# Twenty of the 24 up-projection tiles in fp32r: three passes over split operands, each 128-row block as two 64-row halves of the array

## The chip, the cores and the metric

The program runs on all eight cores of one Trainium2 chip, the same instructions on each with other data. The metric is the device time of one execution, in microseconds of the slowest core. Each core has TensorE (PE in the profile; PEld is its weight load), VectorE (DVE), ScalarE (ACT), GpSimd (POOL) and SyncE (SP), which here only starts transfers.

## The reference, cut to what matters

One layer of a streaming encoder, all in float32. The change lies in the gated feed-forward block at its end:

```python
D_MODEL, D_FF, FFN_CONV = 1024, 3 * 1024, 3
...
h2 = rms_norm(x, norm_g[2])
gate, val = jnp.split(h2 @ w_up, 2, axis=-1)
gate_c, ffn_conv_new = causal_dwconv(gate, ffn_conv_h, ffn_conv_w, ffn_conv_b)
f = (jax.nn.gelu(gate_c) * val) @ w_down
x = x + rms_norm(f, norm_g[3])
```

Each core has 128 rows of the prompt, two rows ahead of them (for the convolution) and 16 rows of a running stream: `N` = 146 columns for the gate, `NY` = 144 for the value. The activations are held with channels on partitions, so these 146 or 144 rows are the moving columns of every matmul of this block.

## The kernel before, in words

`encoder_step` writes out one program for each engine. In order of time it has the first norm and the input projection, the recurrent block, the two attentions, the output projection, the second norm, and then the feed-forward block that the change touches. The input projection already splits its operands: a float32 value is the sum of a high part (a copy rounded to fp32r) and a low part (the value less that copy), and three passes, `PASSES` = high by high, low weight by high activation, high weight by low activation, are summed in PSUM (`channels`, L1277; `tokens`, L1290; `first_pass`, L1336). Its weights are split by `split_hi` on ACT (L520) and `split_lo` on DVE (L813), and all its matmuls stream 256 to 392 columns. `head_scores` (L1402) computes the attention scores of two heads at a time in plain float32: head h has its 64 channels on partitions 0 to 63 or 64 to 127, so two matmuls with 64 rows each, issued one after the other, use the two halves of the array and write two banks.

The feed-forward block has FT = 24 tiles of 128 channels. For tile j the 1 MB unit of `wup` holds gate weights (side 0) and value weights (side 1), each as KD = 8 blocks of 128 by 128. `up(j)` runs 16 float32 matmuls of full height, gate and value, into one bank of `UP_BANKS`; in the trace each float32 matmul is two weight loads and two matmuls, so a tile is 32 of each. `down(j)` multiplies the tile's result `f` by 8 blocks of `wdn`, 16 of each in the trace. The order on TensorE is up(0), up(1), a sum for the norm, and from j = 2 on up(j), down(j-2), then the last two downs:

```python
for j in range(2, FT):
    up(j)
    down(j - 2)
```

The matmuls run on x1 times the norm's gain; the inverse root of the norm is multiplied in afterwards. On DVE, the loop over j waits for `up_done`, takes gate (L1216, L1217) and value (L1224) out of PSUM times that inverse, convolves in three steps (L1218, L1220, L1222), waits for ACT's gelu (L762), and multiplies (L1228, L1229), which releases `f_ready`. `up(j)` waits for `f_ready` of tile j-3, since it writes that tile's bank. SP loads `wup` into a ring of six buffers (`direct`, of which two are called `raw`), each reload waiting for `up_done` of the tile that had the buffer, and `wdn` into a ring of eight. No planner is at work: each engine's order is the order written.

Of the kernel before, what the change touches and what calls it, by code (L numbers as in the profile page):

```python
# [20 lines left out]
F32 = mybir.dt.float32  # L21
F32R = mybir.dt.float32r
# [5 lines left out]
P = 128  # L28
# [69 lines left out]
NDIRECT = NWO + FT  # L98
RING, DOWN_RING = 6, 8
UP_BANKS = (4, 3, 2)  # L100
BV_TILES = [(0, 3), (3, 3), (6, 1)]


# [24 lines left out]
class Chain:  # L128


    def __init__(self, eng, sem):
        self.eng, self.sem, self.n = eng, sem, 0

    def __call__(self, ins):
        self.n += 1
        ins.then_inc(self.sem, 1)
        self.eng.wait_ge(self.sem, self.n)


def encoder_step(nc, i, o):  # L140
    with ExitStack() as ctx:
        def sb(name, shape, dt=F32, stack=ctx):
            return stack.enter_context(nc.sbuf_tensor(name, shape, dt))

        def sem(name):
            return ctx.enter_context(nc.semaphore(name))
# [11 lines left out]
        cum_s = sb("cum_s", [H, SKW])  # L158
        logf = sb("logf", [P, 9, H])
        lru_state = sb("lru_state", [P, LT, 8])  # L160
        raw = [sb(f"raw{k}", [P, SLOT]) for k in range(2)]

        with ExitStack() as s:
# [16 lines left out]
        with ExitStack() as s:  # L180
            sb("before_h_own", [P, 2 * KD * 384], F32, s)
            h_own = sb("h_own", [P, KD, N], F32, s)
        kt_f = sb("kt_f", [P, 2, T])
        kt_b = sb("kt_b", [P, 2, BKW])
        v_f = sb("v_f", [P, 9, DH])
# [19 lines left out]
        with ExitStack() as s:  # L205
            x_own = sb("x_own", [P, KD, N], F32, s)
            with ExitStack() as b:
                band_bias = sb("band_bias", [P, H, BANDW], F32, b)
                band_mask = sb("band_mask", [P, BANDW], F32, b)
                bias_x = sb("bias_x", [72, BANDW], F32, b)  # L210
                mask_x = sb("mask_x", [72, BANDW], F32, b)
                probs = [sb(f"probs{k}", [P, SEQ], F32, b) for k in range(4)]
                probs_t = [sb(f"probs_t{k}", [P, KD, FH + OWN], F32, b) for k in range(2)]
                turned_x = [sb(f"turned_x{k}", [P, HALO_T + 8 * NFB], F32, b) for k in range(2)]
            with ExitStack() as b:
                sq = sb("sq", [P, KD, N], F32, b)
                mix_g = sb("mix_g", [P, KD, N], F32, b)
                x_own_g = sb("x_own_g", [P, KD, N], F32, b)
                tmp = sb("tmp", [P, KD, N], F32, b)
                x1 = sb("x1", [P, KD, N], F32, b)  # L220
                x1_g = sb("x1_g", [P, KD, N], F32, b)
                root = sb("root", [P, N], F32, b)
                ssum = sb("ssum", [P, 3, N], F32, b)
                inv = [sb(f"inverse{k}", [P, N], F32, b) for k in range(2)]
                gate_pad = sb("gate_pad", [P, FT, FPAD], F32, b)
                conv = [sb(f"conv{k}", [P, N], F32, b) for k in range(3)]
                val = [sb(f"val{k}", [P, N], F32, b) for k in range(2)]
                f = [sb(f"f{k}", [P, NY], F32, b) for k in range(3)]
                ffn_state = sb("ffn_state", [P, FT, 2 * FH], F32, b)
        sb("region_h", [P, 2 * KD * T])  # L230

# [46 lines left out]
        inverse_ready, y_ready_pool = sem("inverse_ready"), sem("y_ready_pool")  # L278
        x1_ready, x1_g_ready, tmp_ready = sem("x1_ready"), sem("x1_g_ready"), sem("tmp_ready")
        mix_g_ready, x_own_g_ready = sem("mix_g_ready"), sem("x_own_g_ready")  # L280
        up_done, conv_f_ready = sem("up_done"), sem("conv_f_ready")
        gelu_ready, f_ready = sem("gelu_ready"), sem("f_ready")
        y_ready, stored = sem("y_ready"), sem("stored")
# [55 lines left out]
        def mixed_of(d):  # L339

            return PS[:, LAST_MIX_BANK, 0:N] if d == KD - 1 else regions(MIX_BANKS, N)(d)

        MEAN_BANK = (3, 0, 0)
        BANKS3 = [(0, 3), (3, 3), (6, 2)]
# [166 lines left out]
        def _(act):  # L511
# [245 lines left out]
            load_table(ACT.Gelu_apprx_tanh)  # L757


            for j in range(FT):  # L760
                act.wait_ge(conv_f_ready, j + 1)
                act.activation(conv[j % 3][:, :], conv[j % 3][:, :], ACT.Gelu_apprx_tanh).then_inc(gelu_ready, 1)  # L762


            load_table(ACT.Sqrt)
# [22 lines left out]
        def _(dve):  # L788
# [415 lines left out]
            invert(1, N)  # L1204


            for j in range(FT):
                dve.wait_ge(up_done, j + 1)
                ps = PS[:, UP_BANKS[j % 3], :]
                g, c, v = gate_pad[:, j, :], conv[j % 3], val[j % 2]  # L1210
# [17 lines left out]
                dve.tensor_tensor(f[j % 3][:, 0:OWN], c[:, 0:OWN], v[:, 0:OWN], ALU.mult)  # L1228
                dve.tensor_tensor(f[j % 3][:, OWN:NY], c[:, N - TS:N], v[:, OWN:NY], ALU.mult).then_inc(f_ready, 1)  # L1229


            sum_tiles(2, NY)
            invert(2, NY)
# [4 lines left out]
        def _(pe):  # L1238
# [368 lines left out]
            def up(j):  # L1607
# [21 lines left out]
                                     start=j > 0 and side == 0 and k == 0, stop=k == KD - 1, skip_group_check=True)  # L1629
                last.then_inc(up_done, 1)  # L1630

            def down(j):
                pe.wait_ge(dn_loaded[j % DOWN_RING], 16 * (j // DOWN_RING + 1))
                pe.wait_ge(f_ready, j + 1)
                for d in range(KD):
                    last = pe.matmul(down_of(d), dn[j % DOWN_RING][:, d * P:(d + 1) * P], f[j % 3][:, :],  # L1636
                                     start=j == 0 and d % 3 == 0, stop=j == FT - 1, skip_group_check=True)
                    if j == FT - 1:
                        last.then_inc(mlp_out, 1)
                if j < FT - 1:  # L1640
                    last.then_inc(down_done, 1)
# [2 lines left out]
            up(1)  # L1644
            mean_of_sums(1, N, 3).then_inc(mean_ready, 1)
            for j in range(2, FT):
                up(j)
                down(j - 2)
            down(FT - 2)
            down(FT - 1)  # L1650
# [140 lines left out]
```

## Time and profile before

| | us |
|---|---|
| median of three runs | 398.22 |
| the three runs | 395.18, 398.62, 398.22 |
| the profiled execution, its device time | 399.78 |
| its span on core 7, the slowest | 398.0 |
| spans of the eight cores | 389.7 to 398.0 |
| PE busy, weight loads busy | 365.9 (92%), 341.8 (86%) |
| DVE, ACT, POOL busy | 202.2, 146.1, 14.0 |

The table is to be read against the profiled execution: its rows add up to the span of 398.0 us, 1.8 us less than the device time of the same execution, which is 1.6 us over the median. Busy time of PE counts from a matmul's start to its modelled end, so two overlapping matmuls are counted once, and the mean duration of one (286 ns) is a latency and not the distance at which they follow each other.

### The profile page before, as it was taken

The page shows a single profiled execution, that of the slowest core. Times are in us where ns is not written, and L with a number is a line of the kernel's source. Part 1 is how long each engine was busy: PE and PEld are TensorE (multiplying, and loading weights), DVE is VectorE, ACT ScalarE, POOL GpSimd, SP SyncE. Part 2 cuts the span into 40 slices and gives each one's busy share as a digit, 9 for nine tenths or more (in the row PEclk, how much of TensorE's full clock was granted, in tenths as well). Part 3 has the DMA queues.
Part 4 walks back from the last instruction along what each step waited for, and adds up shares of the span by engine and source line. Part 5 has one row for each costly group of instructions (what it writes and reads, how often), then busy time and mean ns, then how long its engine had stood idle before and what let it go on. Part 6 is the DMA issues. An engine that isn't in the chain of part 4 may idle for free.

```text
span 398.0 us, 6745 instructions; the slowest of 8 cores (389.7 to 398.0 us)
## 1 busy us (share of the span) xinstructions
PE 365.9 (92%) x2821; PEld 341.8 (86%) x2821; DVE 202.2 (51%) x501; ACT 146.1 (37%) x257; POOL 14.0 (4%) x22
## 2 busy tenths in 40 slices
PE   1899999999999989999669999999999999999991
PEld 1889998998998978598457899899999999999991
DVE  2699777293597292801624435844334324324334
ACT  2495534867924868141613552300000000000032
POOL 0000000000000000010071000000000000000002
PEclk9999999999999999999969999999999999999997
DMA  7992025002301402650999528676778877730001
GB/s 163 297 340 90 17 93 213 2 0 107 107 1 56 156 3 83 233 212 20 310 329 349 187 58 366 222 248 243 292 231 272 292 273 252 281 148 2 2 5 59
DMA packets 14789, 65.80 MB, mean 165 GB/s; under 512 B 1936, under 2 KB 3732, under 8 KB 9768
## 3 DMA queue, kind: packets, MB, share of 16 engines
q1 hardware_dynamic: 14760, 65.38, 47.9%
q8 instruction: 22, 0.36, 0.4%
q14 instruction: 7, 0.06, 0.0%
HBM read 63.88 MB, written 1.50 MB: 164 GB/s over the span
## 4 chain that ended last, share of the span: by engine, by line
PE 80%; ACT 6%; DVE 4%; DMA 4%; issue 3%; SPq 1%; POOL 1%; DVEq 0%; ACTq 0%; POOLq 0%
PE PS L1628 22%; PE PS L1277 13%; PE PS L1290 12%; PE PS L1636 12%; PE PS L1336 4%; PE PS L1542 3%; DMA x_in<-in_x 3%; PE PS L1440 2%; PE PS L1259 2%; PE PS L1457 1%; PE PS L1487 1%; PE PS L1402 1%; PE PS L1350 1%; PE PS L1519 1%; DMA cache_v<-in_cvf 1%
## 5 line engine op out<-in xcount | busy, mean ns | idle before, releaser
L1628 PE MATMUL PS<-x_g,direct 128*128 128x144 f32 (+1 forms) x496 | 63.9, 286 | 0.0
L1628 PEld LDWEIGHTS PS<-x_g,direct 128*128 128x128 f32 x496 | 62.3, 189 | 0.1
L762 ACT ACTIVATE conv<-conv 128x146 f32<-128x146 f32 x24 | 7.8, 326 | 121.5 <-DVE conv L1222 121.5
L1636 PE MATMUL PS<-f,dn 128*128 128x144 f32 x384 | 50.7, 286 | 0.9 <-DVE f L1229 0.9
L1636 PEld LDWEIGHTS PS<-f,dn 128*128 128x128 f32 x384 | 48.5, 190 | 1.1 <-issue 1.1
L1216 DVE TENSOR_TENSOR gate_pad<-PS,inverse 128x130 f32<-128x130 f32 x23 | 6.8, 293 | 71.8 <-PE PS L1628 71.8
L1628 PE MATMUL PS<-x_g,raw 128*128 128x146 f32 (+1 forms) x256 | 32.9, 286 | 0.0
L1628 PEld LDWEIGHTS PS<-x_g,raw 128*128 128x128 f32 x256 | 32.2, 189 | 0.0
L629 ACT ACTIVATE gate_r<-PS,par 64x348 f32<-64x348 f32 x24 | 13.1, 547 | 29.3 <-PE PS L1259 27.1
L1277 PE MATMUL PS<-h_lo,w_hi 128*128 128x384 f32 (+1 forms) x128 | 22.3, 328 | 0.0
L1277 PEld LDWEIGHTS PS<-h_lo,w_hi 128*128 128x128 f32 x128 | 20.9, 188 | 1.6 <-issue 1.6
L1277 PE MATMUL PS<-h_hi,w_hi 128*128 128x384 f32 (+1 forms) x128 | 22.3, 328 | 0.0
L1277 PEld LDWEIGHTS PS<-h_hi,w_lo 128*128 128x128 f32 x128 | 20.9, 188 | 1.6 <-issue 1.6
L1277 PE MATMUL PS<-h_hi,w_lo 128*128 128x384 f32 (+1 forms) x128 | 22.2, 328 | 0.0
L1277 PEld LDWEIGHTS PS<-h_hi,w_hi 128*128 128x128 f32 x128 | 20.8, 188 | 0.6 <-issue 0.5
L1336 PE MATMUL PS<-h_hi,w_hi 128*128 128x384 f32 (+1 forms) x48 | 10.7, 361 | 10.6 <-ACT h_hi L536 10.6
L1336 PEld LDWEIGHTS PS<-h_hi,w_hi 128*128 128x128 f32 x48 | 8.2, 207 | 12.1 <-issue 10.4
L1290 PE MATMUL PS<-w_hi,h_hi 128*128 128x260 f32 (+1 forms) x128 | 18.3, 285 | 0.0
L1290 PEld LDWEIGHTS PS<-w_hi,h_hi 128*128 128x128 f32 x128 | 16.3, 188 | 2.2 <-issue 2.2
L1290 PE MATMUL PS<-w_lo,h_hi 128*128 128x260 f32 (+1 forms) x128 | 17.8, 282 | 0.0
L1290 PE MATMUL PS<-w_hi,h_lo 128*128 128x260 f32 (+1 forms) x128 | 17.8, 281 | 0.0
L536 ACT ACTIVATE h_hi<-x_in,par 128x384 fp32r<-128x384 f32 (+1 forms) x24 | 12.1, 573 | 11.7 <-DMA x_in<-in_x 11.7
(216 smaller groups left out, 582.6 us busy)
## 6 DMA issues: line engine op xcount, KB each, us to landing
direct<-in_wup SPq DMA_DIRECT2D x16, 1024.0 KB, 7.3
dn<-in_wdn SPq DMA_DIRECT2D x24, 512.0 KB, 6.7
raw<-in_win SPq DMA_DIRECT2D x8, 1024.0 KB, 6.0
raw<-in_wup SPq DMA_DIRECT2D x8, 1024.0 KB, 6.8
raw<-in_wo SPq DMA_DIRECT2D x2, 1024.0 KB, 8.3
cum_all<-cum_dram SPq DMA_DIRECT2D x1, 2048.0 KB, 9.9
direct<-in_wo SPq DMA_DIRECT2D x2, 1024.0 KB, 14.4
x_in<-in_x SPq DMA_DIRECT2D x4, 384.0 KB, 9.2
```

What stands on the lines that cost most here:

```text
L536: act.activation(h_hi[:, k, c0:c0 + w], x_group(g)[:, k, :], ACT.Copy, scale=par[:, G0 + k:G0 + k + 1]).then_inc(h_hi_ready, 1)
L629: last = act.activation(dst[rows, cols], PS[src, bank, 0:LC], ACT.Sigmoid, bias=par[rows, bias + j:bias + j + 1])
L762: act.activation(conv[j % 3][:, :], conv[j % 3][:, :], ACT.Gelu_apprx_tanh).then_inc(gelu_ready, 1)
L1216: dve.tensor_tensor(g[:, 0:FH + OWN], gate[:, 0:FH + OWN], inv[1][:, 0:FH + OWN], ALU.mult)
L1259: last = pe.matmul(PS[out, bank, 0:LC], gate_w[lower, gate, j, lower], xconvs[j % 2][lower, LC * c:LC * (c + 1)], start=True, stop=True)
L1277: last = pe.matmul(out, weight(u, wp)[:, k, t * P:(t + 1) * P], halves[ap][:, k, cols], start=(m == 0 and k == 0), stop=(m == 2 and k == K ...
L1290: last = pe.matmul(out, halves[ap][:, k, cols], weight(u, wp)[:, k, 0:width], start=(m == 0 and k == 0), stop=(m == 2 and k == KD - 1))
L1336: last = pe.matmul(PS[:, 3 * t + g, 0:w], weight(0, wp)[:, k, t * P:(t + 1) * P], halves[ap][:, k, c0:c0 + w], start=(m, k) == (0, 0), sto ...
L1440: last = pe.matmul(flat[rows, cols], lhs, rhs, start=start, stop=stop, skip_group_check=True)
L1542: last = pe.matmul(mixed_of(d), w[:, k, (d % 2) * P:(d % 2 + 1) * P], mix[:, k, :], start=(d % 3 == 0 or d == KD - 1) and k == BY_LRU[0], ...
L1628: last = pe.matmul(ps[:, side * N:N + side * NY], w[:, side, k, :], x1_g[:, k, cols], start=j > 0 and side == 0 and k == 0, stop=k == KD - ...
L1636: last = pe.matmul(down_of(d), dn[j % DOWN_RING][:, d * P:(d + 1) * P], f[j % 3][:, :], start=j == 0 and d % 3 == 0, stop=j == FT - 1, ski ...
```

## The change

Tiles 0 to 3 stay as they are. From tile 4 (`WHOLE`) on, `up_halves(j)` takes the place of `up(j)`: the normalised activations are computed once (`h2`, in `sq`) and split into `h2_hi` and `h2_lo`; each tile's weights are split by ACT (a copy of 2048 columns to `up_hi`, a ring of three over the old key buffers) and by DVE (the difference, in place over the weights, in two instructions of 1024 columns); three passes of 16 blocks run, and each block is two fp32r matmuls, of partitions 0 to 63 into one bank and of 64 to 127 into another. ACT copies the first bank to SBUF (`up_copy`), DVE adds the second to it. DVE's work on a tile is reordered: product(j-1) and the two halves of the split of tile j+2 stand between the convolution's steps.

```diff
+WHOLE = 4
+UP_PAIRS = ((0, 1), (4, 3))
+HI_RING = 3
...
+        def up_copy(j):
+            return q[:, 2 * (j % 2):2 * (j % 2) + 2, :].rearrange("p t c -> p (t c)")[:, 0:N + NY]
...
+            def split_up_hi(j):
+
+                r = NWO + j
+                if j == WHOLE:
+                    act.wait_ge(stored, 16 * 6)
+                elif j - WHOLE >= HI_RING:
+                    act.wait_ge(up_done, j - HI_RING + 1)
+                act.wait_ge(direct_loaded[r % RING], 16 * (r // RING + 1))
+                act.activation(up_hi[j % HI_RING][:, :], direct[r % RING][:, 0:UNIT], ACT.Copy).then_inc(up_hi_ready, 1)
+
             for j in range(FT):
+                if WHOLE <= j + 2 < FT:
+                    split_up_hi(j + 2)
+                if j >= WHOLE:
+                    act.wait_ge(up_done, j + 1)
+                    if j >= WHOLE + 2:
+                        act.wait_ge(up_taken, j - WHOLE - 1)
+                    act.activation(up_copy(j), PS[:, UP_PAIRS[j % 2][0], 0:N + NY], ACT.Copy).then_inc(up_copied, 1)
                 act.wait_ge(conv_f_ready, j + 1)
                 act.activation(conv[j % 3][:, :], conv[j % 3][:, :], ACT.Gelu_apprx_tanh).then_inc(gelu_ready, 1)
+                if j == 0:
+                    act.wait_ge(h2_ready, 1)
+                    act.activation(h2_hi[:, :, :], sq[:, :, :], ACT.Copy).then_inc(h2_hi_ready, 1)
...
+            def split_up_lo(j, half):
+
+                cols = slice(UNIT // 2 * half, UNIT // 2 * (half + 1))
+                r = (NWO + j) % RING
+                dve.wait_ge(up_hi_ready, j - WHOLE + 1)
+                dve.tensor_tensor(direct_lo[r][:, cols], direct[r][:, cols], up_hi[j % HI_RING][:, cols].bitcast(F32), ALU.subtract)\
+                   .then_inc(up_lo_ready, 1)
...
+            for j in range(WHOLE):
+                take_whole(j)
+                if j == 0:
+                    dve.tensor_tensor(sq[:, :, :], x1_g[:, :, :], spread(1, KD, N), ALU.mult).then_inc(h2_ready, 1)
+                elif j == 1:
+                    dve.wait_ge(h2_ready, 1)
+                    dve.wait_ge(h2_hi_ready, 1)
+                    dve.tensor_tensor(h2_lo[:, :, :], sq[:, :, :], h2_hi[:, :, :].bitcast(F32), ALU.subtract)\
+                       .then_inc(h2_lo_ready, 1)
+                if j + 2 >= WHOLE:
+                    split_up_lo(j + 2, 0)
+                    split_up_lo(j + 2, 1)
+            for j in range(WHOLE, FT):
+                dve.wait_ge(up_copied, j - WHOLE + 1)
+                upper, lower = up_copy(j), PS[:, UP_PAIRS[j % 2][1], :]
+                g, v = gate_pad[:, j, :], val[j % 2]
+                dve.tensor_tensor(g[:, 0:FH + OWN], lower[:, 0:FH + OWN], upper[:, 0:FH + OWN], ALU.add)
+                gate_taken = step.later(dve.tensor_tensor(g[:, FPAD - TS:FPAD], lower[:, FH + OWN:N], upper[:, FH + OWN:N], ALU.add))
+                dve.tensor_tensor(v[:, 0:NY], lower[:, N:N + NY], upper[:, N:N + NY], ALU.add).then_inc(up_taken, 1)
+                step.wait(gate_taken)
+                tap = conv_tap(j, 0)
+                if j > WHOLE:
+                    product(j - 1)
+                step.wait(tap)
+                tap = step.later(conv_tap(j, 1))
+                if j + 2 < FT:
+                    split_up_lo(j + 2, 0)
+                step.wait(tap)
+                conv_tap(j, 2).then_inc(conv_f_ready, 1)
+                if j + 2 < FT:
+                    split_up_lo(j + 2, 1)
+                dve.wait_ge(up_taken, j - WHOLE + 1)
+            product(FT - 1)
...
+            def up_halves(j):
+
+                pair = UP_PAIRS[j % 2]
+                if j == WHOLE:
+                    pe.wait_ge(root_ready, 2)
+                    pe.wait_ge(h2_lo_ready, 1)
+                elif j == WHOLE + 1:
+                    pe.wait_ge(f_ready, WHOLE)
+                else:
+                    pe.wait_ge(up_taken, j - WHOLE - 1)
+                pe.wait_ge(up_hi_ready, j - WHOLE + 1)
+                parts = tuple(part.rearrange("p (s k c) -> p s k c", s=2, k=KD) for part in
+                              (up_hi[j % HI_RING][:, :], direct_lo[(NWO + j) % RING][:, 0:UNIT]))
+                for m, (wp, ap) in enumerate(PASSES):
+                    if m == 1:
+                        pe.wait_ge(up_lo_ready, 2 * (j - WHOLE + 1))
+                    for side, k in [(side, k) for side in range(2) for k in range(KD)]:
+                        cols = slice(0, N) if side == 0 else slice(FH, N)
+                        for bank, rows in zip(pair, (SROWS, HPAD)):
+                            last = pe.matmul(PS[:, bank, side * N:N + side * NY], parts[wp][rows, side, k, :],
+                                             (h2_hi, h2_lo)[ap][rows, k, cols], start=(m, side, k) == (0, 0, 0),
+                                             stop=(m, k) == (2, KD - 1), skip_group_check=True)
+                last.then_inc(up_done, 1)
...
             for j in range(2, FT):
-                up(j)
+                if j < WHOLE:
+                    up(j)
+                else:
+                    up_halves(j)
                 down(j - 2)
```

What is left out are the buffers, the semaphores, the old body of DVE's loop under the name `take_whole(j)`, `product(j)` (the wait for gelu and for `down_done`, then L1228 and L1229 as before) and `conv_tap(j, k)` (L1218, L1220 and L1222 as before).

## Rows read from the trace of the kernel before

**Rows 1.** The page, part 4: the chain that ended last, shares of the span by line.

```profile
PE PS L1628 22%; PE PS L1277 13%; PE PS L1290 12%; PE PS L1636 12%; PE PS L1336 4%; PE PS L1542 3%; DMA x_in<-in_x 3%; PE PS L1440 2%; PE PS L1259 2%; PE PS L1457 1%; PE PS L1487 1%; PE PS L1402 1%; PE PS L1350 1%; PE PS L1519 1%; DMA cache_v<-in_cvf 1%
```

**Rows 2.** The chain of waits in order of time (start us, length us, engine), its last steps.

```profile
372.18 3.95 PE PS L1628 x32
...
378.10 3.95 PE PS L1628 x32
382.05 4.67 PE PS L1636 x38
```

**Rows 3.** Ten tiles: PE, PEld, DVE, ACT, POOL busy, granted clock, DMA share, GB/s.

```profile
289.39:348.53 59.14, 59.14 (x483) 59.14 (x482) 20.67 (x80) 3.27 (x11) 0.00 (x0) 1.00 0.78 270
```

**Rows 4.** Groups of instructions in the tiles' stretch (busy us, mean ns | idle before).

```profile
L1628 PEld LDWEIGHTS PS<-x_g,direct 128*128 128x128 f32 x386 | 48.6, 189 | 0.0
...
L1220 DVE SCALAR_TENSOR_TENSOR conv<-gate_pad,par,conv 128x146 f32<-128x146 f32 x18 | 6.7, 372 | 0.6
...
L1218 DVE TENSOR_SCALAR conv<-gate_pad,par 128x146 f32<-128x146 f32 x18 | 6.4, 356 | 0.6
L762 ACT ACTIVATE conv<-conv 128x146 f32<-128x146 f32 x19 | 6.2, 326 | 106.2 <-DVE conv L1222 106.2
L1224 DVE TENSOR_TENSOR val<-PS,inverse 128x144 f32<-128x144 f32 x18 | 5.4, 301 | 0.0
L1216 DVE TENSOR_TENSOR gate_pad<-PS,inverse 128x130 f32<-128x130 f32 x18 | 5.3, 294 | 63.1 <-PE PS L1628 63.1
L1228 DVE TENSOR_TENSOR f<-conv,val 128x128 f32<-128x128 f32 x18 | 5.3, 292 | 4.2 <-DVE val L1224 4.2
L1229 DVE TENSOR_TENSOR f<-conv,val 128x16 f32<-128x16 f32 x18 | 3.0, 167 | 0.0
L1217 DVE TENSOR_TENSOR gate_pad<-PS,inverse 128x16 f32<-128x16 f32 x18 | 3.0, 165 | 0.0
```

**Rows 5.** Line 1402's instructions: ns shortest/median/longest, first and last start.

```profile
L1402 PEld LDWEIGHTS PS<-kt_b,q x16: 182/186/187, 216.1 to 221.8; 64*128 64x128 f32 x16
L1402 PE MATMUL PS<-kt_b,q x16: 269/430/693, 216.1 to 221.9; 64*128 64x512 f32 x8, 64*128 64x128 f32 x8
```

**Rows 6.** Timeline of weight loads, line 1402 (start us, length us).

```profile
216.08 0.30 PEld L1402 LDWEIGHTS PS<-kt_b,q 64*128 64x128 f32 x4
```

**Rows 7.** Timeline of PE from line 1402's last pairs to line 1542.

```profile
217.04 0.39 PE L1402 MATMUL PS<-kt_b,q 64*128 64x128 f32 x4
217.36 0.52 PE L1542 MATMUL PS<-mix,raw 128*128 128x146 f32 x2
```

**Rows 8.** Weight loads of tile w_hi's matmuls in fp32r, same columns.

```profile
L1290 PEld LDWEIGHTS PS<-w_hi,h_hi x128: 186/188/192, 70.2 to 183.6; 128*128 128x128 f32 x128
```

**Rows 9.** Timeline of weight loads, line 1336, fp32r, after a wait.

```profile
21.72 0.30 PEld L1336 LDWEIGHTS PS<-h_hi,w_hi 128*128 128x128 f32 x2 [1.02 <-ACT h_hi L536]
```

**Rows 10.** Timeline of PE, line 1290: fp32r passes of eight matmuls.

```profile
173.40 1.11 PE L1290 MATMUL PS<-w_hi,h_lo 128*128 128x256 f32 x8
174.34 0.88 PE L1290 MATMUL PS<-w_hi,h_hi 128*128 128x256 f32 x6
```

**Rows 11.** Timeline of PE from line 1457 to line 1402's first pairs.

```profile
220.09 0.76 PE L1457 MATMUL PS<-cst,probs 128*128 128x128 f32 x5 [0.66 <-DVE probs L1126]
220.79 1.13 PE L1402 MATMUL PS<-kt_b,q 64*128 64x512 f32 x4
```

**Rows 12.** Tile w_lo: the split's subtraction.

```profile
L813 DVE TENSOR_TENSOR w_lo<-raw,w_hi x5: 2272/2280/2324, 45.3 to 147.8; 128x2048 fp32r<-128x2048 f32 x4, 128x2080 fp32r<-128x2080 f32 x1
```

**Rows 13.** Line 520: the split's copy.

```profile
L520 ACT ACTIVATE w_hi<-raw x5: 1899/1921/1950, 40.2 to 139.5; 128x2048 fp32r<-128x2048 f32 x4, 128x2080 fp32r<-128x2080 f32 x1
```

**Rows 14.** Tile mix_g: ACT's copy out of PSUM.

```profile
L732 ACT ACTIVATE mix_g<-PS,stat x8: 375/416/497, 235.6 to 242.3; 128x146 f32<-128x146 f32 x8
```

**Rows 15.** Timeline of weight loads, line 1453, transposes.

```profile
188.55 0.50 PEld L1453 LDWEIGHTS PS<-cst,valid 8*128 8x128 f32 x7
```

**Rows 16.** Line 1453's weight loads: ns shortest/median/longest.

```profile
L1453 PEld LDWEIGHTS PS<-cst,valid x7: 132/137/138, 188.5 to 188.9; 8*128 8x128 f32 x7
```

More of the change, by code:

```diff
@@ L132, in __init__, with later, wait @@
         self.eng, self.sem, self.n = eng, sem, 0
+    def later(self, ins):
+        self.n += 1
+        ins.then_inc(self.sem, 1)
+        return self.n
+    def wait(self, n):
+        self.eng.wait_ge(self.sem, n)
     def __call__(self, ins):
@@ L160, in encoder_step @@
         lru_state = sb("lru_state", [P, LT, 8])
+        with ExitStack() as s:
+            direct_lo = [sb(f"direct_lo{k}", [P, SLOT], F32R, s) for k in (0, 1, 2, 3, 5, 4)]
+            direct_lo = direct_lo[0:4] + [direct_lo[5], direct_lo[4]]
         raw = [sb(f"raw{k}", [P, SLOT]) for k in range(2)]
@@ L182, in encoder_step @@
             h_own = sb("h_own", [P, KD, N], F32, s)
+        with ExitStack() as s:
+            up_hi = [sb(f"up_hi{k}", [P, UNIT], F32R, s) for k in range(HI_RING)]
         kt_f = sb("kt_f", [P, 2, T])
@@ L228, in encoder_step @@
                 f = [sb(f"f{k}", [P, NY], F32, b) for k in range(3)]
+                h2_hi = sb("h2_hi", [P, KD, N], F32R, b)
+                h2_lo = sb("h2_lo", [P, KD, N], F32R, b)
                 ffn_state = sb("ffn_state", [P, FT, 2 * FH], F32, b)
@@ L280, in encoder_step @@
         mix_g_ready, x_own_g_ready = sem("mix_g_ready"), sem("x_own_g_ready")
+        h2_ready, h2_hi_ready, h2_lo_ready = sem("h2_ready"), sem("h2_hi_ready"), sem("h2_lo_ready")
+        up_hi_ready, up_lo_ready, up_taken = sem("up_hi_ready"), sem("up_lo_ready"), sem("up_taken")
+        up_copied = sem("up_copied")
         up_done, conv_f_ready = sem("up_done"), sem("conv_f_ready")
@@ L1204, in _, with take_whole @@
             invert(1, N)
-            for j in range(FT):
+            def take_whole(j):
                 dve.wait_ge(up_done, j + 1)
@@ L1229, in _, with product @@
                 dve.tensor_tensor(f[j % 3][:, OWN:NY], c[:, N - TS:N], v[:, OWN:NY], ALU.mult).then_inc(f_ready, 1)
+            def product(j):
+                c, v = conv[j % 3], val[j % 2]
+                dve.wait_ge(gelu_ready, j + 1)
+                dve.wait_ge(down_done, j - 2)
+                dve.tensor_tensor(f[j % 3][:, 0:OWN], c[:, 0:OWN], v[:, 0:OWN], ALU.mult)
+                dve.tensor_tensor(f[j % 3][:, OWN:NY], c[:, N - TS:N], v[:, OWN:NY], ALU.mult).then_inc(f_ready, 1)
+            def split_up_lo(j, half):
[4 more added lines that the diff above has]
+                   .then_inc(up_lo_ready, 1)
@@ new lines, in conv_tap @@
+            def conv_tap(j, k):
+                g, c = gate_pad[:, j, :], conv[j % 3]
+                scale = par[:, FCW + FT * k + j:FCW + FT * k + j + 1]
+                if k == 0:
+                    return step.later(dve.tensor_scalar(c[:, :], g[:, 0:N], scale, par[:, FCB + j:FCB + j + 1], ALU.mult, ALU.add))
+                return dve.scalar_tensor_tensor(c[:, :], g[:, k:k + N], scale, c[:, :], ALU.mult, ALU.add)
+            for j in range(WHOLE):
[10 more added lines that the diff above has]
+                    split_up_lo(j + 2, 1)
```

## The prediction

> **What bounds the kernel now.** I read the chain that ended last first. Its shares by line show the two feed-forward matmuls, L1628 (up) and L1636 (down), with 22% and 12% of the span [rows 1]. In order of time, its last steps repeat with no other engine between them: an up of 3.95 us (378.10 to 382.05) starts every 5.92 us (372.18 to 378.10), so a down takes 1.97 us [rows 2]. The window over ten such tiles has PE busy for all of its 59.14 us, its weight loads too, at a granted clock of 1.00, which is the upper of the clock's two levels, 2.4 GHz, while DVE works 20.67 us, ACT 3.27 us, and the transfers run at 270 GB/s [rows 3]. So TensorE's queue of loads and matmuls is the only thing that sets the time of this stretch. The groups say the same from the other side: DVE sat idle for 63.1 us waiting for L1628, ACT for 106.2 us waiting for DVE [rows 4]. Whatever twenty tiles gain or lose on TensorE goes to the end one for one; what DVE and ACT are given is free as long as it fits under a tile.
>
> **What a tile costs TensorE now.** 32 loads and 32 matmuls in 3.95 us: one pair of load and matmul every 0.123 us. The matmul has 146 or 144 columns and takes two clock cycles a column in float32: 146 x 2 / 2.4 GHz = 0.122 us. So the matmul is the limit and the load is hidden.
>
> **What a tile costs after.** 3 passes x 16 blocks = 48 pairs of halves, each pair two loads and two matmuls. Three questions decide the price of a pair.
>
> Do the halves run side by side? The attention scores of L1402 are such pairs, 64 rows in each half, two banks. Four loads (two pairs) last 0.30 us together, and one lasts 0.186 [rows 5, 6]: the second pair began some 0.11 us behind the first, and the two of a pair together. Four matmuls of 128 columns, two pairs, last 0.39 us, one of them 0.27 [rows 5, 7]: again one pair every 0.11 us. So yes, loads and matmuls of the two halves run side by side.
>
> How long is a load? This is where I expect the change to fail. An fp32r load of 128 columns lasts 188 ns in the records of the input projection, as does the float32 load of the up tiles, 189, and the one of 64 rows, 186 [rows 4, 5, 8]. Two fp32r loads that followed a wait, with nothing ahead of them, last 0.30 us together: the second began 0.30 - 0.19 = 0.11 us after the first [rows 9]. 128 columns x 2 cycles / 2.4 GHz is 0.107 us. So a load costs two cycles a column, whether the number of rows is 64 or 128 and whether the type is float32 or fp32r. In float32 that is hidden under a matmul of 0.122 us; in fp32r, at one cycle a column, the matmul has shrunk under the load.
>
> How long is the fp32r matmul? Eight of 256 columns take 0.94 us, 0.118 each [rows 10], or 0.46 ns a column; 146 columns would be 0.067 us. That is less than the load, so the pair goes at the pace of its loads: at least 0.109 us (the float32 halves), and at most 0.118, what the full-height fp32r matmul takes where load and matmul are equally long, if what it has beyond 0.107 belongs to the load. I take 0.112, nearer to the halves, since the arrangement is theirs and only the type is the other's. 48 x 0.112 = 5.38 us; the ends are 5.23 and 5.66.
>
> **Changing between whole array and halves.** Each of the twenty tiles goes from whole to halves and back, since down stays whole. Both changes are in the trace. From halves to whole: two pairs from 217.04 should let the next start at 217.26, it starts at 217.36, and the first two matmuls then last 0.52 us where 0.12 + 0.29 = 0.41 would do: 0.10 + 0.11 = 0.21 us lost [rows 7]. From whole to halves: the last of five matmuls starts at 220.09 + 0.76 - 0.27 = 220.58, the next should start 0.11 later and starts at 220.79, 0.10 late; the first two pairs of 512 columns last 1.13 us where 0.43 + 0.59 would be 1.02: another 0.10 [rows 11]. I read this as the array being emptied and the first load standing open. Together 0.41 us a tile, lower end 0.2 (if only the emptying is paid, the first load being pulled ahead).
>
> **What is hidden.** DVE, per tile: gate 0.294 + 0.165, value 0.301, three taps 0.356 + 2 x 0.372, product 0.292 + 0.167 [rows 4], and the split 2.28 [rows 12]: 4.6 us, under a tile of 5.38 + 0.41 + 1.97 = 7.76 us. ACT: the split 1.92 [rows 13], gelu 0.326 [rows 4], the copy out of PSUM 0.42 for 146 columns [rows 14], so under 0.8 for 290: 3.1 us. Both fit. The new waits: on ACT the split of tile j+2 stands ahead of the copy of tile j, but it waits only for `up_done` of tile j-1 and a load, and has the whole up of tile j for its 1.92 us; behind it wait the copy, then DVE's additions. DVE's low halves of tile j+2 end some 5.4 us after up j is done, and pass 1 of up j+2 starts over 9 us after it. Product j is now made after up j+1, about 2.4 us behind its end, and down j follows up j+2, more than 5 us later. Were PE's tile to fall to 5 us, DVE would be the next limit. At the start DVE has h2 and its low part (1168 columns each, by the ratio to the split's 2048 columns 1.3 us each) and the first split to fit in ahead of pass 1 of up 4, 4.9 us together. It idles 63.1 / 18 = 3.5 us in each tile [rows 4], has three tiles' time until then, and only pass 1 asks for the low weights, 1.8 us into the tile: I take nothing, at most 2 us once. At the end, tile 23's chain (copy, three additions, taps, gelu, products) is 3.9 us, under the 3.94 us of down 21 and down 22: nothing, at most 0.3. SP issues the same transfers in the same order; a reload waits for an `up_done` that now comes later, and 1.5 MB in 7.8 us is less than the 270 GB/s that run now [rows 3].
>
> **The sum.** Per tile 5.38 + 0.41 - 3.95 = +1.84 us, times 20 = +36.8 us. The profiled execution took 399.8 us (span 398.0), so it would be 436.6; it stands 1.6 us above the median of 398.2, and against that I forecast 435.0.
>
> **Rivals.**
>
> *The load is short for halves in fp32r; faster.* The place is the load of each half. Transposes (L1453) show that a load of 128 columns can go at twice the pace: seven in 0.50 us, one 0.137, so 0.06 us each [rows 15, 16]. Then the matmul sets the pair: 48 x 0.067 + 0.41 - 3.95 = -0.32 us a tile, 391.7 in all (at 0.062, 386.9 if DVE keeps up). The point of decision is (3.95 - 0.41) / 48 = 0.074 us a pair. Against it stand the 188 ns of fp32r and 186 of 64 rows [rows 5, 8]; for it only that no row has both at once. Chance 0.10, a third of it within 1%. The Trainium skill, "TensorE: Matmul & The Clock Gate", Weight-path perf modes, says that a fast load is on for 128 weights of any type that is not FP32; fp32r might pass for one. The rows of fp32r loads do not show it.
>
> *Loads are not hidden by matmuls of the same half; much slower.* Then a pair is 0.109 + 0.067 = 0.176 us: 48 x 0.176 + 0.41 - 3.95 = +4.91 a tile, 496. Against it: today's load and matmul of the same rows make 0.123 us together, not 0.109 + 0.122 [rows 2]. Chance 0.05. The same page, in its Part 3, has a load overlap a running matmul only where the row group differs; by that the time would be this rival's, and the trace of before contradicts it.
>
> *fp32r under 256 columns goes slower.* No row has one. At float32's two cycles a column the pair is 0.124 us: +2.41 a tile, 446. Chance 0.08.
>
> *The halves queue behind one another in fp32r*, so that the change does not do what it says: 96 x 0.109 = 10.5 us, +6.9 a tile, 537. Against it stand the float32 pairs [rows 6, 7]. Chance 0.03.
>
> The forecast keeps 0.74. Its own ends are 5.23 with 0.2 for the change of mode (+29.6, 428) and 5.66 with 0.41 (+42.4, 441); without any cost of mode +25.6, 424. A measurement of this kernel can't tell less than about 1% from no change. The range, 423 to 448, holds the forecast and the 446 case and leaves out the other three, 0.18. Faster by over 1%: 0.07; within 1%: 0.03; slower: 0.90.
>
> **What will show it.** The profile after should have up tiles of 5.4 us in the chain and a tile every 7.7 to 7.8 us; pairs of matmuls 0.11 us apart, loads still 188 ns; 0.1 us of idle on PE at each change between whole and halves; DVE and ACT idle for PE, each with a third or more of a tile to spare. The prediction is wrong if up tiles last under 3.6 us, or if PE waits for `up_lo_ready` or `up_taken` in the steady stretch.

## The result, and the profile after

The changed kernel takes 432.7 us (median of four runs) against 397.4 us before: a ratio of 1.087, with a 95% interval of 1.082 to 1.092. Executions in which cores of one die got a lower granted clock are left out of the ratios here and below: one of these four (453.9 us, two cores at 0.92), one of the kernel before in a later series (451.8 us, four cores at 0.81 to 0.84) and one of the two with 110 moving columns (552.2 us, four cores at 0.72 to 0.74). The forecast was 435.0 us, slower, with a range of 423 to 448. The profiled execution of the changed kernel took 433.1 us, its span 431.3.

The chain of waits of the changed kernel, from its first tiles in halves (L1754) and the downs between them (L1763), and its end:

```profile
263.92 5.51 PE PS L1754 x96
269.43 2.16 PE PS L1763 x16
271.58 5.51 PE PS L1754 x96
...
407.49 2.16 PE PS L1763 x16
409.64 5.51 PE PS L1754 x96
415.16 4.87 PE PS L1763 x38
```

The pattern of [rows 2] is still there, TensorE alone with nobody between its steps, but a tile now comes every 7.66 us (263.92 to 271.58) in place of 5.92: up 5.51 in place of 3.95, down 2.16 in place of 1.97. Over the 19 tiles from 263.92 to 409.64 the mean is 7.67. 20 x (7.67 - 5.92) = 35.0 us, and the medians are 35.3 us apart. Little else took part: from the start of up 3 to that of up 4 it was 5.91 us before and is 5.92 now (258.00 to 263.92), and from the start of the last downs to the end of the span 15.95 us before (382.05 to 398.0) and 16.1 now (415.16 to 431.3), 0.2 of it in the downs, 4.87 us in place of 4.67. The two profiled spans are only 33.3 us apart, because tile 4 began at 265.74 us in the one of before and at 263.92 in this one. The code ahead of tile 4 differs only by the start of the split, and the start of tile 4 on the slowest core varied from 260.9 to 266.3 us over the profiles of this document; a single execution is therefore best read by its tile and not by its total.

The groups of the stretch of 271.58 to 409.64 us, with the busy time, the mean duration and the idle time before them:

```profile
L1754 PE MATMUL PS<-h_hi,direct_lo 64*128 64x144 f32 (+1 forms) x576 | 35.1, 272 | 0.0
...
L1754 PEld LDWEIGHTS PS<-h_hi,direct_lo 64*128 64x128 f32 x576 | 33.6, 188 | 0.0
...
L1290 DVE TENSOR_TENSOR direct_lo<-direct,up_hi 128x1024 fp32r<-128x1024 f32 x24 | 29.2, 1218 | 0.0
```

The load of 64 rows in fp32r lasts 188 ns, as in [rows 8], and the matmul 272. The window over ten of its tiles (busy PE, PEld, DVE, ACT, POOL; granted clock; DMA share; GB/s) shows the rest of the prediction: PE busy throughout at a clock of 1.00, DVE with half of its time free, the transfers at 208 GB/s where they ran at 270 [rows 3].

```profile
271.58:348.28 76.70, 76.70 (x1123) 74.47 (x1122) 39.48 (x101) 25.41 (x30) 0.00 (x0) 1.00 0.59 208
```

The changes between whole array and halves, in the timeline of PE:

```profile
271.51 2.01 PE L1754 MATMUL PS<-h_hi,up_hi 64*128 64x146 f32 x32
273.36 1.95 PE L1754 MATMUL PS<-h_hi,direct_lo 64*128 64x146 f32 x32
275.15 1.95 PE L1754 MATMUL PS<-h_lo,up_hi 64*128 64x146 f32 x32
277.03 2.23 PE L1763 MATMUL PS<-f,dn 128*128 128x144 f32 x16
...
279.18 0.34 PE L1754 MATMUL PS<-h_hi,up_hi 64*128 64x146 f32 x2
```

These rows give the price of a pair by itself, without the ends of the tile. The second pass begins at 273.36 and the third at 275.15, so 16 pairs take 1.79 us, 0.112 each; 48 of them are 5.37 us. The first pass takes 0.06 us more (271.51 to 273.36 is 1.85), lost at the first load of the tile. The third takes 0.09 more (275.15 to 277.03 is 1.88): the down starts that much late. So 0.15 us of the up are the changes of mode.

The down's 16 matmuls last 2.23 us from the first start to the last modelled end, where 15 x 0.1225 + 0.286 = 2.12 would do: 0.10 to 0.11 us stand open ahead of its second matmul. The next up starts 2.15 us after the down (277.03 to 279.18) where 16 x 0.1225 = 1.96 would do, so another 0.09 us is lost there. The changes cost 0.15 + 0.20 = 0.35 us a tile, and 5.37 + 1.96 + 0.35 is the tile, 7.67 to 7.68. The 0.09 us ahead of either start may be the emptying of the array; the rows show the delay and not its reason.

### The profile page after: what moved, and what is told of

The parts are those of the page before. It is cut to its first block, busy times and chain, and to the rows that moved or that the text cites. A ratio compares the mean times of both kernels' runs of the same rounds, so it can differ in the third digit from the quotient of the medians.

```text
span 431.3 us, 9444 instructions; the slowest of 8 cores (423.6 to 431.3 us)
## 1 busy us (share of the span) xinstructions
PE 402.7 (93%) x4101; PEld 373.2 (87%) x4101; DVE 244.0 (57%) x543; ACT 191.5 (44%) x298; POOL 13.6 (3%) x22
## 4 chain that ended last, share of the span: by engine, by line
PE 83%; ACT 5%; DVE 4%; issue 3%; DMA 2%; SPq 1%; POOL 1%; DVEq 0%; ACTq 0%; POOLq 0%
PE PS L1754 26%; PE PS L1380 12%; PE PS L1763 12%; PE PS L1393 11%; PE PS L1439 4%; PE PS L1645 3%; DMA x_in<-in_x 2%; PE PS L1731 2%; PE PS L1543 2%; PE PS L1362 2%; PE PS L1622 2%; PE PS L1560 1%; PE PS L1505 1%; PE PS L1453 1%; PE PS L1590 1%
## 5 line engine op out<-in xcount | busy, mean ns | idle before, releaser
L1763 PE MATMUL PS<-f,dn 128*128 128x144 f32 x384 | 52.8, 292 | 0.9 <-DVE f L1274 0.9
L1763 PEld LDWEIGHTS PS<-f,dn 128*128 128x128 f32 x384 | 48.2, 190 | 2.6 <-issue 1.0
L1754 PE MATMUL PS<-h_hi,up_hi 64*128 64x146 f32 (+1 forms) x640 | 40.2, 275 | 0.0
L1754 PEld LDWEIGHTS PS<-h_hi,up_hi 64*128 64x128 f32 x640 | 37.2, 188 | 2.9
L1754 PE MATMUL PS<-h_hi,direct_lo 64*128 64x146 f32 (+1 forms) x640 | 39.0, 272 | 0.0
L1754 PE MATMUL PS<-h_lo,up_hi 64*128 64x146 f32 (+1 forms) x640 | 39.0, 272 | 0.0
L1754 PEld LDWEIGHTS PS<-h_hi,direct_lo 64*128 64x128 f32 x640 | 37.3, 188 | 0.0
L1754 PEld LDWEIGHTS PS<-h_lo,up_hi 64*128 64x128 f32 x640 | 37.3, 188 | 0.0
L1290 DVE TENSOR_TENSOR direct_lo<-direct,up_hi 128x1024 fp32r<-128x1024 f32 x28 | 33.9, 1218 | 0.0
L801 ACT ACTIVATE q<-PS 128x290 f32<-128x290 f32 x20 | 8.2, 412 | 46.1 <-PE PS L1754 46.1
L792 ACT ACTIVATE up_hi<-direct 128x2048 fp32r<-128x2048 f32 x14 | 26.6, 1898 | 0.0
L1380 PEld LDWEIGHTS PS<-h_hi,w_hi 128*128 128x128 f32 x128 | 20.8, 188 | 0.6 <-issue 0.5
L1439 PE MATMUL PS<-h_hi,w_hi 128*128 128x384 f32 (+1 forms) x48 | 10.5, 354 | 10.8 <-ACT h_hi L560 10.8
```

The costliest lines, as they stand in the source:

```text
L792: act.activation(up_hi[j % HI_RING][:, :], direct[r % RING][:, 0:UNIT], ACT.Copy).then_inc(up_hi_ready, 1)
L1290: dve.tensor_tensor(direct_lo[r][:, cols], direct[r][:, cols], up_hi[j % HI_RING][:, cols].bitcast(F32), ALU.subtract)\
L1380: last = pe.matmul(out, weight(u, wp)[:, k, t * P:(t + 1) * P], halves[ap][:, k, cols], start=(m == 0 and k == 0), stop=(m == 2 and k == K ...
L1439: last = pe.matmul(PS[:, 3 * t + g, 0:w], weight(0, wp)[:, k, t * P:(t + 1) * P], halves[ap][:, k, c0:c0 + w], start=(m, k) == (0, 0), sto ...
L1754: last = pe.matmul(PS[:, bank, side * N:N + side * NY], parts[wp][rows, side, k, :], (h2_hi, h2_lo)[ap][rows, k, cols], start=(m, side, k) ...
```

## The experiments

### fp32r at full height

```diff
-                        for bank, rows in zip(pair, (SROWS, HPAD)):
-                            last = pe.matmul(PS[:, bank, side * N:N + side * NY], parts[wp][rows, side, k, :],
-                                             (h2_hi, h2_lo)[ap][rows, k, cols], ...
+                        last = pe.matmul(PS[:, pair[k % 2], side * N:N + side * NY], parts[wp][:, side, k, :],
+                                         (h2_hi, h2_lo)[ap][:, k, cols], ...
```

> The 48 fp32r blocks of tiles 4 to 23 run at full height (128 rows), even blocks into one bank and odd ones into the other, so that the join by ACT and DVE stays as it is and the array is never divided. My theory (a block goes at the pace of its weight load, and 0.43 us of a tile is the change between whole array and halves): a block every 0.110 to 0.118 us, up 5.3 to 5.66 us, down back at 1.97, a tile 7.25 to 7.63 us, and 424 to 432 us in all against 432.7 of the changed kernel. Rival (the halves are what lets a load hide under a matmul in fp32r): a block of load plus matmul, 0.17 us, a tile of 10 us or more and over 480 us.

Measured: 425.6 us, 1.073 times the kernel before (1.067 to 1.079). Its chain of waits, up (L1753) and down (L1762):

```profile
263.15 5.32 PE PS L1753 x48
268.46 2.00 PE PS L1762 x16
270.47 5.32 PE PS L1753 x48
```

The starts of its second and third pass in the timeline of PE:

```profile
272.05 1.95 PE L1753 MATMUL PS<-h_hi,direct_lo 128*128 128x146 f32 x16
273.83 1.95 PE L1753 MATMUL PS<-h_lo,up_hi 128*128 128x146 f32 x16
```

16 blocks in 1.78 us are 0.111 to 0.112 us each, with one load and one matmul of 128 rows: the same as for two of 64 rows side by side. So the halves win nothing on a block; they cost the changes, 7.67 - 7.32 = 0.35 us a tile, 7 us in all, which is what the rows of the changed kernel gave. At full height the change from up to down costs nothing that can be seen: 48 x 0.1117 + 16 x 0.1225 is 7.32. The rival, that only the halves hide a load, is out.

### Half of the stationary columns

```diff
-                            last = pe.matmul(PS[:, bank, side * N:N + side * NY], parts[wp][rows, side, k, :],
+                            last = pe.matmul(PS[SROWS, bank, side * N:N + side * NY], parts[wp][rows, side, k, 0:64],
```

> The stationary operand of each half has 64 of its 128 columns, so only the first 64 channels of each tile are computed; moving columns and number of instructions stay. My theory (a load costs two cycles a column of the stationary operand): a load takes 0.055 us, the matmul of 146 columns (0.061 to 0.067) becomes the limit, a pair every 0.065 to 0.072 us, up 3.3 to 3.7 us, a tile 5.5 to 5.8 us if DVE keeps up with it (its work is 5.0 to 5.4 us a tile), about 390 to 396 us. Rival (a fixed price for each load and matmul instruction, whatever its size): a tile stays at 7.67 us, 432 us.

Measured: 392.4 us in one execution. Its chain of waits, and its second and third pass in the timeline of PE:

```profile
275.93 3.44 PE PS L1754 x96
279.37 2.16 PE PS L1763 x16
281.52 3.44 PE PS L1754 x96
```

```profile
282.62 1.25 PE L1754 MATMUL PS<-h_hi,direct_lo 64*64 64x146 f32 x32
283.71 1.26 PE L1754 MATMUL PS<-h_lo,up_hi 64*64 64x146 f32 x32
```

The same 192 instructions of the up, the same moving columns and type, and up falls from 5.51 to 3.44 us. 16 pairs take 1.09 us, 0.068 each, and (3.44 - 0.15) / 48 = 0.069 says the same; [rows 10] gave 0.067 for an fp32r matmul of 146 columns. A tile is 5.60 us. This says two things: the load's columns set the pace in the changed kernel, and an fp32r matmul of 146 columns streams at about the 0.46 ns a column that one of 256 takes. The rival with a fixed price per instruction is out, and so is the prediction's rival of a slower fp32r under 256 columns.

### Fewer moving columns: 72, then 110

```diff
-                            last = pe.matmul(PS[:, bank, side * N:N + side * NY], parts[wp][rows, side, k, :],
-                                             (h2_hi, h2_lo)[ap][rows, k, cols], ...
+                            last = pe.matmul(PS[:, bank, side * N:side * N + 72], parts[wp][rows, side, k, :],
+                                             (h2_hi, h2_lo)[ap][rows, k, cols.start:cols.start + 72], ...
```

> The matmuls of the halves stream 72 columns in place of 146 and 144; the other columns of gate and value are not computed. Loads and everything else stay. My theory (the load sets the pace): a tile stays at 7.67 us, pairs 0.110 us apart, about 432 us. Rival (an fp32r matmul of fewer than 256 columns streams at more than one cycle a column and it is the matmul that takes the 0.110 us): a pair at 0.06 us, a tile near 5.3 us, some 385 us.

The halves of 146 and 144 would be 73 and 72; a version with 73 columns gave no result, so both have 72.

Measured: 523.8 us in one execution, far outside both expectations, because of something that neither theory spoke of: the granted clock fell, on all eight cores. On core 0, the chain of waits, and then the windows of the first tile in halves and of a later stretch (columns as above):

```profile
258.91 5.48 PE PS L1755 x96
264.39 3.81 PE PS L1764 x16
268.21 7.67 PE PS L1755 x96
```

```profile
258.91:264.39 5.48, 5.48 (x98) 5.43 (x97) 5.14 (x12) 2.43 (x3) 0.00 (x0) 0.99 0.70 260
...
300.00:400.00 100.00, 100.00 (x892) 97.61 (x890) 31.78 (x80) 20.32 (x24) 0.00 (x0) 0.59 0.37 127
```

The first tile in halves still ran at a clock of 0.99, and took 5.48 us with half of the columns, against 5.51: the columns are not the limit. From the down behind it on, the clock went back and forth between its two levels, 1.2 and 2.4 GHz, with a mean of 0.59 from 300 to 400 us, and everything on TensorE, loads and the unchanged downs included (3.81 us in place of 2.16), slowed with it. What the engine had done ahead of the fall were the 96 matmuls of 72 columns of this first tile; on core 1, the slowest, the clock fell within them, and the tile took 7.69 us. Whether the fewer columns brought the fall about is not shown: the kernel ran once, and two of the three lower clocks named in the result came up with all the columns.

The stretches at the lower level tell what a load costs in clock cycles. From 276 to 292 us core 0 stood at a granted clock of 0.50, which is 1.2 GHz:

```profile
283.31 3.53 PEld L1755 LDWEIGHTS PS<-h_hi,direct_lo 64*128 64x128 f32 x32
286.72 3.53 PEld L1755 LDWEIGHTS PS<-h_lo,up_hi 64*128 64x128 f32 x32
```

16 pairs in 3.41 us are 0.213 each, or 256 cycles for 128 stationary columns, two cycles a column. The matmuls beside them have only 72 columns, some 0.07 us at this level (an estimate, twice 72 x 0.46 ns), and can't be what took 0.213.

The run gives one good tile at the upper level for the question asked, so it was asked again with 110 columns.

> The changed kernel with 110 moving columns in place of 146 and 144; the other columns of gate and value are not computed. With 72 columns the granted clock fell in this stretch, which hid what was asked; this asks it again with more columns. My theory (the load sets the pace): if the clock stays at its upper level, pairs stay 0.110 us apart, up 5.5 us, a tile 7.67 us, 432 us in all. Rival (the matmul sets the pace, in proportion to its columns): pairs at 0.083 us, a tile of 6.4 us, 406 us. If the clock falls in part, the tiles at the upper level decide.

Measured: 432.9 us in one execution. Its chain of waits:

```profile
263.97 5.50 PE PS L1754 x96
269.47 2.16 PE PS L1763 x16
271.62 5.50 PE PS L1754 x96
```

5.50 us with 110 columns, 5.51 with 146: the load sets the pace, and the rival's 6.4 us a tile is out.

### Two ups, then two downs

```diff
                 if j < WHOLE:
                     up(j)
+                    down(j - 2)
                 else:
                     up_halves(j)
-                down(j - 2)
+                    if j % 2 == 1:
+                        down(j - 3)
+                        down(j - 2)
```

> From tile 4 on the order is up, up, down, down in place of up, down, up, down: the same instructions with half as many changes between whole array and halves. My theory (each change costs 0.2 us of TensorE): 7.45 us a tile on average in place of 7.67, 20 changes fewer, 4.3 us less in all, 428.4 us. Rival (what a tile has over 48 pairs and 16 matmuls is waiting for semaphores): no change, 432.7 us, or slower where a product is late for its down.

Measured: 429.5 us (ratio to before 1.085, 1.077 to 1.092, which overlaps the changed kernel's interval). The chain of waits shows it without that noise, and below it the timeline of PE from the one up to the other:

```profile
260.89 10.87 PE PS L1754 x192
271.76 4.12 PE PS L1763 x32
275.88 10.87 PE PS L1754 x192
```

```profile
279.44 1.95 PE L1754 MATMUL PS<-h_lo,up_hi 64*128 64x146 f32 x32
281.23 1.95 PE L1754 MATMUL PS<-h_hi,up_hi 64*128 64x146 f32 x32
```

Two tiles in 14.99 us, 7.50 each, 0.17 less than 7.67. The expectation was 0.21, half of 0.42; what was saved is half of the 0.35 that the rows of the changed kernel give. From one up to the next nothing is lost: the last pass of the first up takes 1.79 us (279.44 to 281.23), as any pass in the middle of a tile. So the whole of the 0.35 us belongs to the change of mode, and none to the change of tile. The rival of waiting for semaphores is out, since all the semaphores are still there.

### Plain float32 in halves

```diff
-                for m, (wp, ap) in enumerate(PASSES):
-                    ...
+                w = direct[(NWO + j) % RING][:, 0:UNIT].rearrange("p (s k c) -> p s k c", s=2, k=KD)
+                for side, k in [(side, k) for side in range(2) for k in range(KD)]:
+                    ...
+                        last = pe.matmul(PS[:, bank, side * N:N + side * NY], w[rows, side, k, :], sq[rows, k, cols], ...
```

> The halves and their join without fp32r: from tile 4 on each block is two plain float32 matmuls of 64 rows into two banks (four loads and four matmuls in the trace), with the weights as loaded; DVE makes no low parts, ACT still copies the weights. My theory: the pair goes at the float32 matmul's 0.122 to 0.124 us, so up is 32 x 0.123 + 0.2 = 4.15 us, down 2.16, a tile 6.3 to 6.4 us against 5.92 before: the halves cost 0.4 us a tile, 8 us in all (405 us), and bring nothing. Rival (the halves themselves slow the stream, and fp32r is not to blame): a tile near the changed kernel's 7.67 us, some 430 us.

Measured: 408.4 us in one execution, with 397.6 for the kernel before beside it. Its chain of waits, up (L1743) and down (L1752):

```profile
272.61 4.16 PE PS L1743 x64
276.76 2.16 PE PS L1752 x16
278.92 4.16 PE PS L1743 x64
```

6.31 us a tile, 0.39 over 5.92. So 20 tiles account for 7.8 us of the 10.8; tile 4 began at 266.3 us in this execution, later than in any other profile here. In float32 the changes of mode cost the 0.39 us a tile that the float32 rows of before had promised (0.41). Of the changed kernel's +1.75 us a tile, 0.35 (in fp32r) to 0.39 (in float32) come with the halves, and the other 1.36 to 1.40 with 48 pairs of load and matmul in fp32r in place of 32 in float32.

### More work for DVE

```diff
                 if j + 2 < FT:
                     split_up_lo(j + 2, 1)
+                    step(dve.tensor_tensor(sq[:, 0:7, :], sq[:, 0:7, :], sq[:, 0:7, :], ALU.max))
```

> The changed kernel with 1.1 us more work on DVE in every tile from 4 to 21 (a maximum of 1022 columns with itself, at the end of DVE's work on the tile). My theory (DVE has 2 us or more to spare in a tile): a tile stays at 7.67 us, 432 us. Rival (DVE's split is on the way of the tile): a tile of 8.8 us, some 452 us.

Measured: 432.8 us in one execution, and the same tile of 5.51 + 2.16 us. In the window of ten tiles DVE is busy for 50.83 us where it was 39.48, and PE for all 76.70 of both:

```profile
271.58:348.28 76.70, 76.70 (x1124) 74.47 (x1124) 50.83 (x111) 25.46 (x30) 0.00 (x0) 1.00 0.61 208
```

So the split on DVE is hidden with more than 1.1 us to spare, and a lighter DVE would not have saved the change.

### Fewer loads: both activations behind one load

```diff
-                for m, (wp, ap) in enumerate(PASSES):
-                    ...
+                for side, k in [(side, k) for side in range(2) for k in range(KD)]:
+                    cols, n = (slice(0, N), N) if side == 0 else (slice(FH, N), NY)
+                    pe.matmul(PS[:, pair[side], 0:2 * n].rearrange("p (t c) -> p t c", t=2), parts[0][:, side, k, :],
+                              h2_both[:, k, :, cols], ...
+                    last = pe.matmul(PS[:, pair[side], 0:n], parts[1][:, side, k, :], h2_hi[:, k, cols], ...
```

> Full height, and the high weights are loaded once for both moving operands: a block is one fp32r matmul of 292 (288) columns, high weights by high and low activations side by side, and one of 146 (144), low weights by high activations, so 32 loads a tile in place of 48; gate and value have a bank each, and the join adds the two parts. The same products as in the changed kernel. My theory (the next matmul starts when both the running one and the next load are done, load 0.110, 292 columns 0.133): 16 x (0.133 + 0.110) = 3.89 us an up, 1.97 to 2.00 a down, 5.86 to 5.9 us a tile, and 395 to 398 us, as before. Rival (a price for each instruction, so that loads and matmuls add up or the split work of DVE, 4.8 us, shows): a tile of 6.3 us or more, over 404 us.

Measured: 399.4 us, 1.002 times the kernel before (0.9995 to 1.0045). In its chain of waits only the downs have rows of their own; the ups fill the time between them:

```profile
287.09 2.00 PE PS L1762 x16
292.99 2.00 PE PS L1762 x16
298.88 2.00 PE PS L1762 x16
```

A tile of 5.90 us, an up of 3.90 against the 3.89 worked out. With a third of the loads gone the same arithmetic in fp32r costs what plain float32 costs, and not more. A price for each instruction is ruled out above, so it is the number of loads, and not fp32r as such, that made the change slow.

### A cheaper load: the parts in two bytes

> fp32r at full height as in the run before it, but all blocks into one bank; ACT copies gate and value out of it (three copies), DVE adds nothing, so DVE has about 0.76 us less a tile. It is the partner of the next run, which differs in the type alone. My theory: a block every 0.110 us, a tile of 7.3 us as with two banks, about 424 us; DVE's lighter load moves nothing. Rival (alternating banks cost or save time): a tile more than 0.1 us away from 7.32.

> The same kernel as the one before with the parts in float16 in place of fp32r: weights times 64 and activations times 16, each split into a float16 high and low part, three passes at full height, the sum scaled by 1/1024 on ACT. My theory says only that the load sets the pace; the question is what sets the load. If it is the four bytes of an fp32r weight, a load of two-byte weights takes one cycle a column, 0.055 us, the matmul of 146 columns (0.061 to 0.067) is the limit, up is 3.0 to 3.3 us, a tile 5.0 to 5.3 us, DVE's 4.2 us still fits, and the kernel takes 20 x 0.6 to 0.9 us less than before: 378 to 385 us, faster than both. If it is the number of columns whatever the type, a tile stays at 7.3 us and the kernel at 424.

The edit of the second against the first (ACT copies gate and value out of one bank in both; the passes run at full height):

```diff
-            up_hi = [sb(f"up_hi{k}", [P, UNIT], F32R, s) for k in range(HI_RING)]
+            up_hi = [sb(f"up_hi{k}", [P, UNIT], F16, s) for k in range(HI_RING)]
+            up_lo = [sb(f"up_lo{k}", [P, UNIT], F16, s) for k in range(HI_RING)]
...
-                act.activation(up_hi[j % HI_RING][:, :], direct[r % RING][:, 0:UNIT], ACT.Copy)...
+                act.activation(up_hi[j % HI_RING][:, :], direct[r % RING][:, 0:UNIT], ACT.Copy, scale=64.0)...
...
-                dve.tensor_tensor(direct_lo[r][:, cols], direct[r][:, cols], up_hi[...][:, cols].bitcast(F32), ALU.subtract)
+                dve.scalar_tensor_tensor(up_lo[j % HI_RING][:, cols], direct[r][:, cols], 64.0, up_hi[...][:, cols], ALU.mult, ALU.subtract)
```

Measured: 423.9 us for fp32r in one execution, and 381.6 us for float16 (median of six), 0.959 times the kernel before (0.955 to 0.963): faster than both kernels. The two chains of waits, fp32r first (L1748 and L1757), then float16 (L1750 and L1759):

```profile
269.06 5.32 PE PS L1748 x48
274.37 2.00 PE PS L1757 x16
276.38 5.32 PE PS L1748 x48
```

```profile
261.66 2.28 DVE up_lo L1294 x2
263.99 2.23 PE PS L1750 x32
266.22 2.01 PE PS L1759 x16
268.23 3.09 PE PS L1750 x48
271.32 2.01 PE PS L1759 x16
273.33 3.09 PE PS L1750 x48
```

and the records (shortest, median, longest) of the fp32r loads of the low weights, then of the float16 passes with them:

```profile
L1748 PEld LDWEIGHTS PS<-h_hi,direct_lo x320: 192/192/192, 263.2 to 404.0; 128*128 128x128 f32 x160
...
L1750 PEld LDWEIGHTS PS<-h_hi,up_lo x320: 95/98/99, 264.0 to 361.8; 128*128 128x128 f16 x160
L1750 PE MATMUL PS<-h_hi,up_lo x320: 223/227/237, 264.0 to 361.9; 128*128 128x146 f16 x80, 128*128 128x144 f16 x80
```

The load lasts 98 ns in place of the 192 of its partner in fp32r (188 in [rows 8]), a block takes 3.09 / 48 = 0.064 us, and a tile 5.10 us, with the same number of passes, instructions and columns. The two kernels differ in the type of the parts, the scaling, and the instruction of the split; the record of the load itself says that the type of the weights is what set the load. The scales of 64 and 16 were run on the data of this kernel alone. The first tile is the one place where the split shows: the chain runs through DVE's low part (261.66, 2.28 us) to the first up in float16, once. How much faster a load alone would be is not shown, since the matmul sets the pace again.

## Why the prediction was right, point by point

- *TensorE alone sets the tile's time*: held. The chain has no other engine in the stretch, and 1.1 us more on DVE moved nothing.
- *The halves run side by side, loads and matmuls both*: held, a pair every 0.112 us.
- *A load costs two cycles a column, in 64 rows as in 128, in fp32r as in float32*: held for these two types (records of 188 to 192 ns; 0.213 us a pair at 1.2 GHz; half of the columns brought the pair down to the matmul's 0.068 us). It is the step that decided the sign. The run in float16 bounds it: in two bytes the load is cheaper.
- *The fp32r matmul of 146 columns takes 0.067 us and is hidden*: held, 0.068 with half of the stationary columns, and 72 and 110 moving columns left the up at 5.48 and 5.50 us.
- *0.112 us a pair, ends 0.109 and 0.118*: held, 16 pairs in 1.79 us. There is some luck in the third digit: the prediction took a value between two ends, and said no more for it than that the arrangement was that of the float32 halves. At full height it is 0.111 to 0.112 too, so the halves are not what set it. What it has over the 0.107 of two cycles a column stays open.
- *The changes between whole array and halves, 0.41 us a tile*: the mis-sized term, 0.35. The place was right, and the size holds for float32 (0.39), from whose rows it was read. In fp32r one of its four parts is smaller: the first load of the up stands open for 0.06 us and not for 0.10, while the other three are 0.09, 0.09 and 0.10. That is 0.06 us a tile, 1.2 us in all, and most of the 1.5 by which the tiles' +36.8 us missed 35.3. The other 0.8 us between 435.0 and 432.7 is the lower median before, 397.4 in place of 398.2.
- *Split, copy, waits and transfers are hidden*: held. DVE was busy for 3.95 us of a tile, where the sum of single durations gave 4.6, since the records of neighbouring instructions overlap; ACT for 2.54, where it gave 3.1, since the copy of 290 columns took 0.41 and not 0.8. Both errors lay on the safe side. Loads hide behind matmuls of the same rows too: at full height a load and a matmul take 0.112 us a block, where load and matmul in turn would need 0.109 + 0.067. The rule of the Trainium skill that stood behind the second rival ("TensorE: Matmul & The Clock Gate", Part 3: a load overlaps a running matmul only in another row group) is contradicted by it once more.
- *What will show it*: the up was to take 5.4 us in the chain and takes 5.51, since the chain counts 0.15 us of the changes to it; 7.67 us a tile falls just under the 7.7 to 7.8 that were named.
- *The faster rival, a short load in fp32r halves*: out in fp32r, 188 ns; in float16 the load took 98. The Trainium skill, "TensorE: Matmul & The Clock Gate", Weight-path perf modes, has fast loads for 128 weights of any type but FP32. The float16 rows, 98 ns, agree with it, and the fp32r rows, 188, behave as its FP32.

The second rival's 496 us, the 446 of a slow fp32r, and the 537 of halves in turn did not happen; each has a run above that excludes it.

## What to carry to other kernels

Before trading one float32 matmul for three in a narrower mode, price the weight loads and not only the streamed columns. In fp32r, with 128 stationary columns, the load (a block every 0.112 us) and not the matmul set the pace at 72, 110 and 146 moving columns, and at 256 the matmul did (0.118). In between, an estimate puts the point at 0.112 us / 0.46 ns, some 240 columns. Below it the pairs of load and matmul are what is to be counted (32 before, 48 after). If a split in parts is wanted all the same, two things were shown to help: parts of two bytes, if the values allow it, and more columns streamed behind each load. Dividing the array in halves brought nothing on blocks that fill all 128 rows, and the two changes between whole and divided array cost 0.35 us a tile.

## What the runs showed of the hardware that was not expected

- In the one execution with 72 columns the granted clock averaged 0.59 over 100 us, and the kernel took 523.8 us, 91 more than with twice the columns; no other experiment's profile shows a fall in this stretch. The cause is open. The weight loads slowed with the clock, as the matmuls did (0.213 us a pair at the lower level, 0.112 at the upper), so a kernel bound by its loads pays in full.
- The same 128 columns load in 98 ns as float16 and in 188 to 192 ns as fp32r, and three passes in float16 at 0.064 us a block make the faster kernel, 381.6 us.
- The changes of mode cost less in fp32r than in float32, 0.35 us a tile and 0.39, and a change from one up to the next in the same mode cost nothing: 1.79 us for its 16 pairs.
